# Two wide sweeps of an input projection read in rows that are whole multiples of 512 bytes

**Trace summary.** How to read it: one execution, slowest core, us unless ns; L and a number is a source line. 1 busy time by engine, 2 the same in 40 slices (tenths; PEclk the granted TensorE clock), 3 DMA queues, 4 the chain that set the end, 5 groups by cost and what they waited for, 6 DMA issues and landing times.

```text
span 503.1 us, 4890 instructions; the slowest of 8 cores (498.5 to 503.1 us)
## 1 busy us (share of the span) xinstructions
PE 318.8 (63%) x2250; PEld 143.7 (29%) x2250; DVE 37.3 (7%) x83; ACT 37.7 (7%) x70; POOL 31.0 (6%) x79
## 2 busy tenths in 40 slices
PE   0699967766656373695636554899994454556563
PEld 0664433332221120231322111477671110010110
DVE  0230000000200000000100000330120001010000
ACT  2310300001000000100000000450000000000000
POOL 0288200000100000000000000000000000000000
PEclk9999988997789587797957877699998556775657
DMA  8999999999999999999999999999999999999990
GB/s 223 329 328 334 331 335 336 323 340 344 338 309 355 334 335 338 334 337 344 334 337 345 338 337 336 315 318 338 340 313 321 343 337 340 332 341 349 333 327 36
DMA packets 15079, 162.99 MB, mean 324 GB/s; under 512 B 1593, under 2 KB 2750, under 8 KB 8014
## 3 DMA queue, kind: packets, MB, share of 16 engines
q1 hardware_dynamic: 14576, 162.40, 96.4%
q10 hardware_dynamic: 482, 0.27, 0.3%
HBM read 162.41 MB, written 0.26 MB: 323 GB/s over the span
## 4 chain that ended last, share of the span: by engine, by line
DMA 52%; PE 23%; issue 21%; SPq 2%; DVE 1%; ACT 1%; POOL 0%; POOLq 0%; DVEq 0%
DMA ring<-w_in_dram 37%; PE bank L565 6%; DMA ring<-mla_w_ukT_dram 5%; DMA ring<-mla_w_uv_dram 5%; DMA ring<-mla_w_uq_dram 3%; PE bank L393 3%; PE bank L425 3%; DMA x_tok<-x_dram 2%; PE bank L365 2%; PE bank L345 2%; SPq L321 2%; PE bank L398 1%; PE bank L561 1%; PE bank L381 1%; PE bank L485 1%
## 5 line engine op out<-in xcount | busy, mean ns | idle before, releaser
L425 PE MATMUL bank<-ring,h_own 128*32 128x512 f32 x384 | 73.3, 839 | 0.0
L419 PE MATMUL bank<-h_all,ring 128*16 128x256 f32 x32 | 14.8, 560 | 78.2 <-DMA ring<-w_in_dram 78.2
L345 PE MATMUL bank<-ring,h_all 128*32 128x256 f32 (+1 forms) x256 | 38.4, 744 | 28.4 <-DMA ring<-w_out_dram 19.4
L393 PE MATMUL bank<-ring,h_all 128*128 128x512 f32 x64 | 39.7, 706 | 18.4 <-DMA ring<-w_in_dram 17.3
L425 PEld LDWEIGHTS bank<-ring,h_own 128*32 128x32 f32 x384 | 21.4, 151 | 37.5 <-issue 36.8
L565 PE MATMUL bank<-h_all,ring 128*128 128x256 f32 x128 | 30.8, 395 | 0.0
L419 PEld LDWEIGHTS bank<-h_all,ring 128*16 128x16 f32 x32 | 2.0, 102 | 87.4 <-DMA ring<-w_in_dram 82.9
L421 PE MATMUL bank<-ring,h_own 128*32 128x256 f32 x128 | 26.5, 572 | 0.0
L565 PEld LDWEIGHTS bank<-h_all,ring 128*128 128x128 f32 x128 | 24.4, 196 | 4.9 <-issue 1.8
L345 PEld LDWEIGHTS bank<-ring,h_all 128*32 128x32 f32 x256 | 8.9, 140 | 56.2 <-DMA ring<-w_out_dram 29.0
L345 PE MATMUL bank<-ring,yaT 128*32 128x512 f32 x64 | 12.8, 945 | 14.3 <-DMA ring<-w_branch_dram 14.3
(11 more groups left out here) (182 smaller groups left out, 227.5 us busy)
## 6 DMA issues: line engine op xcount, KB each, us to landing
ring<-w_in_dram SPq DMA_DIRECT2D x16, 3592.0 KB, 25.2
ring<-w_in_dram SPq DMA_DIRECT2D x16, 2080.0 KB, 25.3
ring<-w_branch_dram SPq DMA_DIRECT2D x12, 2048.0 KB, 27.9
ring<-w_in_dram SPq DMA_DIRECT2D x16, 1024.0 KB, 21.0
ring<-w_out_dram SPq DMA_DIRECT2D x8, 2048.0 KB, 27.7
ring<-mla_w_uq_dram SPq DMA_DIRECT2D x4, 768.0 KB, 15.8
x_tok<-x_dram SPq DMA_DIRECT2D x2, 1024.0 KB, 10.1
ring<-mla_w_ukT_dram SPq DMA_DIRECT2D x1, 2048.0 KB, 27.6
```

What stands on the lines that cost most here:

```text
L345: last = mm(dst[group(j), 0:width], stationary(kt, j), w[:, t, j * width:(j + 1) * width], start=kt == 0 and not opened, stop=kt == n * kt ...
L393: mm(bank[tb], tokens, w[:, LORA:2 * LORA], start=first, stop=end)
L419: mm(bank[LR_BANK][0:G_RANK, 0:SEQ], w[:, 0:G_RANK], hT[:, kt, :], start=first, stop=end)
L425: last = mm(bank[GATE_BANKS[n]][group(j), :], h_own[:, kt, :], w[:, at:at + NCOL], start=first, stop=end)
```

**Old kernel.**

| What | Value |
| --- | --- |
| Time, median of 2 runs | 506.27 us (504.79 to 507.75) |
| The profiled execution's own time | 504.88 us |
| Span of the profiled execution, slowest core | 503.1 us (cores: 498.5 to 503.1) |
| TensorE matmuls busy | 318.8 us (63%) |
| VectorE, ScalarE, GpSimd busy | 37.3, 37.7, 31.0 us |
| Moved by DMA on this core | 162.99 MB, mean 324 GB/s |
| Chain that ended last | DMA 52%, PE 23%, issue 21% |

**Task.**

```python
SPLIT_SIZES = (512, 512, 64, 1024,      # c_q, c_kv, k_rope, z_a
               1024, 1024,              # u_b, z_b
               512, 512, 1024,          # q_c, k_c, v_c
               16, 1024,                # gate_lr, z_c
               3 * 2048)                # gates
h = rmsnorm(x, norm_g)
proj = h @ w_in                         # (256, 2048) @ (2048, 13392)
y_a = mla_branch(c_q, c_kv, k_rope, ...) * silu(z_a)
y_b = pool_branch(u_b, ...) * silu(z_b)
y_c = gla_branch(q_c, k_c, v_c, gate_lr, ...) * silu(z_c)
p = einsum('bsnw,nwd->bsnd', stack([y_a, y_b, y_c]), w_branch)
g = sigmoid(gates.reshape(B, S, 3, 2048) + b_merge)
out = rmsnorm(x + sum(g * p) @ w_out, final_norm)
```

**Modification.** The row of a slot of "a" grows from 4160 to 4224 columns (16,640 to 16,896 bytes, 33 times 512): 64 columns behind the last needed one are read as well. The row of a slot of "g" grows from 7184 to 7296 columns (28,736 to 29,184 bytes, 57 times 512): it begins 112 columns earlier, at column 6096, and ends where it ended. No matmul takes the added columns. The places in the ring follow from the sizes.

```diff
-A_COLS = C_QC
-G_COLS = G_RANK + WIDTH + 3 * D
+A_COLS = C_QC + ROPE
+G_COLS = P + WIDTH + 3 * D
+G_FIRST = C_GATES + 3 * D - G_COLS
 A_KROPE, A_ZA, A_UB = C_KROPE, C_ZA, C_UB
-G_ZC, G_GATES = G_RANK, G_RANK + WIDTH
+G_LR, G_ZC, G_GATES = C_LR - G_FIRST, C_ZC - G_FIRST, C_GATES - G_FIRST
...
-        "a": w_in_d[:, :, 0:A_COLS], "g": w_in_d[:, :, C_LR:C_LR + G_COLS],
+        "a": w_in_d[:, :, 0:A_COLS], "g": w_in_d[:, :, G_FIRST:G_FIRST + G_COLS],
...
-                w_z = w[:, A_ZA:].rearrange("p (s n) -> p s n", s=3)
+                w_z = w[:, A_ZA:C_QC].rearrange("p (s n) -> p s n", s=3)
...
-                    mm(bank[LR_BANK][0:G_RANK, 0:SEQ], w[:, 0:G_RANK], hT[:, kt, :], start=first, stop=end)
+                    mm(bank[LR_BANK][0:G_RANK, 0:SEQ], w[:, G_LR:G_ZC], hT[:, kt, :], start=first, stop=end)
```

**Effect.** The kernel now needs 0.94% more time.

The changed kernel takes 511.0 us (median of 12 runs, 508.63 to 513.64) against 506.45 us before (median of 11 runs, 504.33 to 509.5). The ratio is 1.0094, with a 95% interval of 1.0069 to 1.0119: 0.0094 x 506.45 = 4.8 us slower, between 3.5 and 6.0. The profiled execution took 510.34 us, its slowest core 508.6 us.

What follows compares the result with a forecast made beforehand. The prediction took the weight transfers to set the end. Added bytes cost 4.3 us at full price, 0.9 us with both sweeps at 340 GB/s; it booked two thirds of the upper bound, +2.9 us, giving 509.2 us, range 504.5 to 511.5.

Steps and rivals of the forecast that it cites:

- The direction: Whole kernel: slower by 2.9 us; chance 0.97 of within 2%, 0.02 of slower and 0.01 of faster by over 2%.
- What bounds the kernel: Both sweeps: weight transfers set the end, the ring's queue working 96.4% of sixteen engines' span while TensorE waits for landings.
- The order of the work: Ring: every slot still fits in the same order and overwrites the same older slots, so waits for room stay.
- The price of the added bytes: Both sweeps: 0.52 MB at 332 GB/s and 0.92 MB at 338 GB/s add 1.6 + 2.7 = 4.3 us.
- the give-back: Both sweeps: whole 512-byte multiples might reach 340 GB/s, leaving 0.9 us more; two thirds of the upper bound, +2.9 us, booked.
- The strongest way to the other side: Both sweeps reach 345 GB/s if partial row ends or unaligned ring places cost more: 3.2 us less, 503 us.

**Why the prediction was right, and where one step missed.**

**Main cause: the bytes.** The kernel is 4.8 us slower because each core reads 1.44 MB more through a queue that is full from end to end, and pays for them at the rate of everything else: 1.44 MB at about 336 GB/s is 4.3 us. In the packets of the traces the widened rows took 4.0 us more of the engines' time and all others the same. The same bytes read in rows that are no whole multiples of 512 bytes cost 4.2 us (ratio 1.0083, interval 1.0063 to 1.0103, against 1.0094 for the change); reading 3.54 MB more cost 13.4 us; beginning every slot of the ring at a whole multiple of 512 bytes, without added bytes, cost nothing (ratio 1.0003). The direction, "within 2%, slower", and the range, 504.5 to 511.5 us, held.

**What bounds the kernel** was read rightly. The page shows the ring's queue at 96% of sixteen engines' span before and after, and TensorE's matmuls busy for only 63% and 65% of the span. The matmul that opens each slot of the second sweep waits for the landing of `w_in` in both traces, and its last start moved from 316.7 to 321.4 us in the mean of the cores.

**The order of the work** was said to stay, as every slot overwrites the same older ones. Worked out from the lists of both kernels, each of the 76 slots waits for the same older slot as before. The counts of packets (14,576 both times) and of instructions (4890) are the same, and placing all slots at whole multiples changed nothing that shows (interval 0.9989 to 1.0017), so no hidden cost of the places in the ring shows either.

**The price of the added bytes**, 1.6 us for the first wide sweep ("a") and 2.7 us for the second ("g"), 4.3 us in all, is the term that came true: 4.8 us (3.5 to 6.0) measured, and in the trace 1.5 us by the end of the first and 4.7 us by the end of the second.

**The step that failed is the give-back.** The prediction took a third off that sum, down to 2.9 us and 509.2 us, because rows of whole multiples might move at the 340 GB/s of the output matrix rather than at 332 and 338. Nothing that shows came back: the mean rate of the eight cores in the two sweeps was 335.2 and 337.5 GB/s before, 335.5 and 337.1 after. Differences between stretches of one core were put down to the lengths of the rows. The 2 GB/s of "g" were mostly scatter: in the changed kernel the output matrix itself showed 337 GB/s on that core, and in the mean of the cores "g" had 339.8 GB/s from 180 to 300 us before. The 8 GB/s of "a" were in the main a real distance (333.9 GB/s from 20 to 110 us in the mean, 340.8 for the output matrix), but whole lengths left it as it was (334.3 after). With the give-back at zero the sum is 506.3 + 4.3 = 510.6 us, 0.4 us from what was measured. How small a give-back could still hide is set by the ratios of whole and odd lengths, 1.0094 and 1.0083: about 1 us. The 509.2 us were 1.8 us short, 1.4 of them by this term; the range held because its upper end, 511.5 us, also covers the full price.

**Why wholeness gave nothing.** The change made the lengths of the rows whole, but not their starts. A row of `w_in` is 53,568 bytes, 104.6 times 512, so the next row starts 320 bytes further within a block of 512; after the change seven rows in eight still start inside one. Padding the matrix's rows to 53,760 bytes, with not a byte more read, made the kernel before faster: ratio 0.9948 (0.9917 to 0.998), 2.6 us by the ratio and 1.8 us in the mean of the cores. With the change's bytes on top, the padded matrix gave 1.0048. In the packets of the traces the padding saved 3 to 4 ns a row, in rows of 16,640 bytes (785.8 to 781.7 ns) as in rows of 28,736 (1342.6 and 1343.6 to 1339.7 ns). The Trainium skill, "DMA: Bandwidth & Descriptors", section "How a descriptor splits into AXI transactions", states a rule that fits: a first transaction begins at the 256-byte boundary below the start, and what it fetches ahead of the start is unused but takes its time, while a leftover at the end is a smaller transaction. An estimate by that page: on average 96 bytes lie between a row's start and that boundary, over 4 parts of 2048 rows 0.79 MB, 2.3 us at the 338 GB/s of the trace. By that rule whole lengths save nothing and whole starts do, which agrees with the ratios of 1.0083 for odd lengths against 1.0094 for whole ones, and of 0.9948 for starts at multiples of 256 bytes. That it is the boundary, and not some other effect of the new distance between rows, was not separated by a run.

**The strongest way to the other side**, 503 us from both sweeps at 345 GB/s, did not come about for the same reason: whole lengths and places raised no rate, and in the mean of the cores the sweeps stayed at 335.5 and 337.1 GB/s.

**What stays open:** reading much further costs more than the average rate says. With both sweeps widened by 3.54 MB the kernel paid 13.4 us (12.2 to 14.6) where 10.5 us were worked out, and with sweep "a" alone widened by 1.57 MB 6.4 us (4.4 to 8.5) for 4.7 us. In both the mean rate from 20 to 120 us was 337.1 GB/s instead of the 340.4 GB/s of the unwidened kernel with whole places in the ring, on the same chip. By the packets the rows of "a" took 0.4 to 0.7 us longer than their bytes at the old rate, and the engines were idle 0.7 us longer, which is within the scatter of the cores; the cause was not found. For the change itself the excess is within the interval.

**What to carry to other kernels.**

Where a DMA queue is full from the first to the last microsecond, price added bytes at the stage's own rate and book no discount for tidier lengths unless a run shows one. In long rows (here 16 to 29 KB each) the length modulo 512 bytes was worth nothing that showed; look at where the rows start, which the pitch of the matrix (the distance from row to row in memory) decides, and pad the pitch rather than the transfer. Here the padding was done before the kernel ran and is not in its time. A difference of 1 to 2% in GB/s between two stretches of one core may be scatter, and where all cores show it, it still does not name its cause: average over the cores, and change the suspected cause alone.

**What the runs showed of the hardware that was not expected.**

- The start of the rows mattered where their length did not: 48 unread columns behind each row of the matrix gave a ratio of 0.9948 (0.9917 to 0.998) with the same packets and bytes, and 0.35% less time with the change's bytes (1.0048 against 1.0083); by the packets 3 to 4 ns a row, at 16,640 and at 28,736 bytes alike.
- A core whose TensorE clock fell to 0.79 for 80 us, with 444 ns a matmul in place of 395, was only 4.45 us behind the kernel before at the start of the output matrix, of which it had lost 4.2 us before that stage; its DMA share was 0.99 meanwhile.
- Lengthening the rows of sweep "a" to 17,408 bytes went with 337.1 GB/s from 20 to 120 us, in two kernels, against 338.8 GB/s with rows of 16,832 bytes and 340.4 GB/s with rows of 16,640. This is not explained.
